# Splitting each unit of weights in two halves, with a wait for each half

## The diff under test

Each unit is split in two instructions on each engine: the first half of its tiles, then the last half, and each has its own event. TensorE waits before a tile for the half that holds it. The transfer into a raw slot waits for the second half of the unit three before. Nothing else differs; the matmuls and their order are the same.

```diff
--- before.py
+++ after.py
@@ -208,6 +208,11 @@
             _, tiles, cols = units[n]
             return [x[n % SPLIT_SLOTS][:, 0:tiles * cols].rearrange("p (t c) -> p t c", c=cols) for x in (w_hi, w_lo)]
 
+        def unit_halves(n):
+
+            _, tiles, cols = units[n]
+            return slice(0, tiles // 2 * cols), slice(tiles // 2 * cols, tiles * cols)
+
 
         class Soft:
             def __init__(self, name, scope):
@@ -377,18 +382,20 @@
                         e.wait_ge(*s.at(event))
                     emptied[k] = []
 
-            def take(u):
-                if u not in split_seen:
-                    split_seen.add(u)
-                    e.wait_ge(*w_lo_full.at(u))
-                return parts(u)
+            def take(u, t):
+
+                part = u, 2 * t // units[u][1]
+                if part not in split_seen:
+                    split_seen.add(part)
+                    e.wait_ge(*w_lo_full.at(part))
 
             def half_F(u, m, x, k0, bk):
-                w, (_, tiles, cols) = take(u), units[u]
+                w, (_, tiles, cols) = parts(u), units[u]
                 if m == 0:
                     clear(bk)
                 ps = half(bk).rearrange("p (m n) -> p m n", n=S)
                 for t in range(tiles):
+                    take(u, t)
                     for i, (wi, ai) in enumerate(PASSES):
                         mm = e.matmul(ps[:, m, :], w[wi][:, t, m * P:(m + 1) * P], x[ai][:, k0 + t, :],
                                       start=t == 0 and i == 0, stop=t == tiles - 1 and i == 2)
@@ -872,11 +880,11 @@
 
                 while split[0] <= min(n, len(units) - 1):
                     u = split[0]
-                    _, tiles, cols = units[u]
                     if u >= SPLIT_SLOTS:
                         e.wait_ge(*psum_full.at(("unit", u - SPLIT_SLOTS)))
                     e.wait_ge(*raw_full[u % RAW_SLOTS].at(u))
-                    e.activation(w_hi[u % SPLIT_SLOTS][:, 0:tiles * cols], raw[u % RAW_SLOTS][:, 0:tiles * cols], ACT.Copy).then_inc(*w_hi_full.next(u))
+                    for k, sl in enumerate(unit_halves(u)):
+                        e.activation(w_hi[u % SPLIT_SLOTS][:, sl], raw[u % RAW_SLOTS][:, sl], ACT.Copy).then_inc(*w_hi_full.next((u, k)))
                     split[0] += 1
 
             def turned_hi(dst, block, key, tiles, t0, banks, gain=None):
@@ -1261,11 +1269,10 @@
             def lo_to(n):
                 while split[0] <= min(n, len(units) - 1):
                     u = split[0]
-                    _, tiles, cols = units[u]
-                    size = tiles * cols
-                    h, l = w_hi[u % SPLIT_SLOTS][:, 0:size], w_lo[u % SPLIT_SLOTS][:, 0:size]
-                    e.wait_ge(*w_hi_full.at(u))
-                    e.tensor_tensor(l, raw[u % RAW_SLOTS][:, 0:size], h.bitcast(F32), ALU.subtract).then_inc(*w_lo_full.next(u))
+                    for k, sl in enumerate(unit_halves(u)):
+                        h, l = w_hi[u % SPLIT_SLOTS][:, sl], w_lo[u % SPLIT_SLOTS][:, sl]
+                        e.wait_ge(*w_hi_full.at((u, k)))
+                        e.tensor_tensor(l, raw[u % RAW_SLOTS][:, sl], h.bitcast(F32), ALU.subtract).then_inc(*w_lo_full.next((u, k)))
                     split[0] += 1
 
             def lower(lo, src, hi, event):
@@ -1846,7 +1853,7 @@
                     u = loaded[0]
                     src, tiles, cols = units[u]
                     if u >= RAW_SLOTS:
-                        e.wait_ge(*w_lo_full.at(u - RAW_SLOTS))
+                        e.wait_ge(*w_lo_full.at((u - RAW_SLOTS, 1)))
                     e.dma_start(raw[u % RAW_SLOTS][:, 0:tiles * cols].rearrange("p (t c) -> p t c", c=cols), src).then_inc(*raw_full[u % RAW_SLOTS].next(u))
                     loaded[0] += 1
```

## What the kernel has to compute

```python
D_MODEL = 1024; SEQ = 256; DEPTH = 4; FFN_HIDDEN = 2816
def swiglu(x, w_gate_up, w_down):
    g, u = jnp.split(x @ w_gate_up, 2, axis=-1)
    return (jax.nn.silu(g) * u) @ w_down
...
for i in range(DEPTH):
    y = mixer(h, ...)                                   # attention or gated linear attention
    h = layer_norm(DN_ALPHA * h + y, ln1_g[i], ln1_b[i])
    h = layer_norm(DN_ALPHA * h + swiglu(h, ffn_w_gate_up[i], ffn_w_down[i]), ln2_g[i], ln2_b[i])
```

## Where the time went without the edit

| what | value |
|---|---|
| time, median of 3 runs | 2105.27 us (2103.59 to 2106.41) |
| profiled execution, its own time | 2110.19 us |
| span of the profiled execution | 2108.4 us |
| TensorE (PE) busy | 1951.5 us, 93% |
| TensorE weight loads (PEld) busy | 1770.7 us, 84% |
| VectorE (DVE) busy | 1152.1 us, 55% |
| ScalarE (ACT) busy | 881.2 us, 42% |
| mean granted TensorE clock | 0.967 of full speed |
| transfers | 344.57 MB, mean 163 GB/s |

### One profiled run, no edit

The page is one execution under the profiler, slowest core; times in us unless marked ns, Lnnn a source line. Parts: engine busy times, 40 slices in busy tenths (PEclk is TensorE's granted clock), DMA queues, the critical chain, the costliest instruction groups (busy, mean ns, idle before and its releaser), DMA issues.

```text
span 2108.4 us, 29951 instructions
## 1 busy us (share of the span) xinstructions
PE 1951.5 (93%) x13026; PEld 1770.7 (84%) x13026; DVE 1152.1 (55%) x1292; ACT 881.2 (42%) x1121; POOL 40.8 (2%) x61
## 2 busy tenths in 40 slices
PE   6899999979999977999999899999998998998998
PEld 4778997758998876899788899889977886987996
DVE  3556545555554665545556555464546856645553
ACT  2454443442443353444345344244435534434442
POOL 0000000000000000000000000000000000000000
PEclk9999999988999998999999999999999998999999
DMA  5645554532655632555473455455546324625552
GB/s 188 207 139 160 180 182 160 183 120 100 206 186 188 209 125 80 165 187 189 158 253 109 141 186 186 167 173 185 192 146 205 111 85 147 237 92 170 180 180 80
DMA packets 245960, 344.57 MB, mean 163 GB/s; under 512 B 9581, under 2 KB 211949, under 8 KB 245830
## 3 DMA queue, kind: packets, MB, share of 16 engines
q1 hardware_dynamic: 244816, 341.95, 49.1%
q10 hardware_dynamic: 918, 0.63, 0.1%
q0 software_dynamic: 96, 0.08, 0.0%
HBM read 341.51 MB, written 1.13 MB: 163 GB/s over the span
## 4 chain that ended last, share of the span: by engine, by line
PE 58%; DVE 10%; ACT 6%; issue 2%; DMA 2%; POOL 1%; SPq 1%; POOLq 0%; ACTq 0%
PE bank L393 30%; PE bank L407 25%; DVE w_lo L1268 4%; ACT w_hi L879 3%; PE bank L421 1%; DMA w_raw<-a_w_qkv 1%; ACT c_p L976 1%; PE bank L554 0%; DMA w_raw<-c_w_qkv 0%; SPq L1881 0%; DVE work L1358 0%; PE bank L544 0%; ACT a_p L976 0%; DVE resid L1361 0%; POOL stats L1788 0%
## 5 line engine op out<-in xcount | busy, mean ns | idle before, releaser
L1268 DVE TENSOR_TENSOR w_lo<-w_raw,w_hi 128x2048 fp32r<-128x2048 f32 (+1 forms) x309 | 698.7, 2262 | 640.1 <-ACT w_hi L879 639.5
L879 ACT ACTIVATE w_hi<-w_raw 128x2048 fp32r<-128x2048 f32 (+1 forms) x309 | 582.4, 1891 | 517.6 <-PE bank L393 234.1
L393 PE MATMUL bank<-xT_hi,w_hi 128*128 128x256 f32 x2496 | 716.2, 287 | 2.8 <-ACT b_silu_r L1079 2.8
L393 PE MATMUL bank<-xT_lo,w_hi 128*128 128x256 f32 x2496 | 710.1, 284 | 0.0
L393 PE MATMUL bank<-xT_hi,w_lo 128*128 128x256 f32 x2496 | 709.8, 284 | 0.0
L393 PEld LDWEIGHTS bank<-xT_hi,w_hi 128*128 128x128 f32 x2496 | 483.2, 194 | 13.6 <-issue 8.9
L393 PEld LDWEIGHTS bank<-xT_lo,w_hi 128*128 128x128 f32 x2496 | 483.2, 194 | 0.2
L393 PEld LDWEIGHTS bank<-xT_hi,w_lo 128*128 128x128 f32 x2496 | 482.9, 193 | 0.0
L407 PE MATMUL bank<-w_hi,xT_hi 128*128 128x256 f32 (+2 forms) x656 | 227.7, 347 | 51.2 <-DVE work L1315 17.3
L407 PE MATMUL bank<-w_lo,xT_hi 128*128 128x256 f32 (+2 forms) x656 | 222.6, 339 | 0.0
L407 PE MATMUL bank<-w_hi,xT_lo 128*128 128x256 f32 (+2 forms) x656 | 222.0, 338 | 0.0
(11 more groups left out here) (277 smaller groups left out, 1830.2 us busy)
## 6 DMA issues: line engine op xcount, KB each, us to landing
w_raw<-ffn_w_gate_up SPq DMA_DIRECT2D x88, 1024.0 KB, 5.1
w_raw<-ffn_w SPq DMA_DIRECT2D x66, 1024.0 KB, 5.1
w_raw<-ffn_w_down SPq DMA_DIRECT2D x44, 1024.0 KB, 4.8
w_raw<-a_w_qkv SPq DMA_DIRECT2D x24, 1024.0 KB, 5.9
w_raw<-w_in SPq DMA_DIRECT2D x18, 1024.0 KB, 5.0
w_raw<-b_w_in SPq DMA_DIRECT2D x12, 1024.0 KB, 5.0
w_raw<-c_w_qkv SPq DMA_DIRECT2D x12, 1024.0 KB, 5.1
w_raw<-a_w_o SPq DMA_DIRECT2D x8, 1024.0 KB, 4.8
```

Of the source, the lines that this page charges most:

```text
L393: mm = e.matmul(ps[:, m, :], w[wi][:, t, m * P:(m + 1) * P], x[ai][:, k0 + t, :], start=t == 0 and i == 0, stop=t == tiles - 1 and i == 2)
L879: e.activation(w_hi[u % SPLIT_SLOTS][:, 0:tiles * cols], raw[u % RAW_SLOTS][:, 0:tiles * cols], ACT.Copy).then_inc(*w_hi_full.next(u))
L1268: e.tensor_tensor(l, raw[u % RAW_SLOTS][:, 0:size], h.bitcast(F32), ALU.subtract).then_inc(*w_lo_full.next(u))
```

## A guess before measuring

The prediction took TensorE, busy 93% of the span, to bound the kernel. Gains of 11 us from its direct waits and 7 us from other pairs, less 2 us, made 16 us off 2105: 2089 us, range 2076 to 2102.

## Timing with the edit

Faster: a run takes 1.4% less time than it did.

| what | before | after |
|---|---|---|
| time, median of 4 runs each | 2104.43 us | 2075.86 us (2072.97 to 2077.36) |
| ratio, 95% interval | | 0.9861 (0.9848 to 0.9873) |
| profiled execution, its own time | 2110.19 us | 2075.87 us |
| its span | 2108.4 us | 2074.1 us |
| TensorE busy / span less busy | 1951.5 / 156.9 us | 1941.2 / 132.9 us |

The kernel became 28.6 us faster by the medians, 1.4%. (The median before is of the three runs named ahead and a fourth.) The two profiled executions differ by 34.3 us of span, so what follows shows where, and overstates how much.

What follows compares the result with a forecast made beforehand.

Steps and rivals of the forecast that it cites:

- half of the other pairs' gain struck out: Chain's other 20 copy-subtraction pairs, followed by softmax steps or a transfer: 0.7 us each, 14 us, half taken, 7 us.
- the price of 2 us: Longer subtractions where an engine works alone in the chain: some 15 subtractions, 2 us lost in all.
- The term for TensorE's early start: TensorE's 11 direct waits for the split, 14.2 us: first tile 1.9 us sooner, about 1.3 us kept each, some 11 us.
- The added waits in TensorE's queue: In the feed-forward stages, where TensorE runs without a break at 120 ns a matmul, the added waits should cost nothing.
- The rival built on them: 309 added waits cost some 60 ns each without slack, 18 us, plus 8 from delayed softmax: 2115 us; slower 0.08.
- The price of the second instruction: Splitting each unit costs 0.17 us of ScalarE and 0.14 us of VectorE, counting only where one works alone in the chain.

## Review

### Why the prediction was right in direction and too small

The forecast was 2089 us, a gain of 16 us, with 2076 us as its lower bound; measured were 2075.86 us, a gain of 28.6 us.

**The main cause.** The gain is the overlap of ScalarE's copy with VectorE's subtraction of the same unit of weights. Before, the subtraction waited for the whole copy; 4.24 us from the start of the one to the end of the other became 3.45 us. Above all it acts where these pairs stand in VectorE's queue ahead of the norm that closes a stage, and so delay the next stage's input. With the copy in one instruction again, and the subtraction still in halves, the gain fell to 4 us; with halves only in the first four units of each stage, 48 of 309, it was 17 us. In the profiles the stretches around the eleven stage boundaries, each from 30 matmuls before the first with weights of the next stage to 130 behind it, became 17.3 us shorter with the change, and 17.1 us shorter with those 48 units alone.

**The step that failed: half of the other pairs' gain struck out.** Beside TensorE's direct waits, the forecast counted 20 pairs of copy and subtraction at 0.7 us, 14 us, and took half of it, 7 us, "because another path takes over". With TensorE's earlier start taken away again, so that only this term and the price of 2 us were left, the gain was 26 us, with what the clock gave, and not 5. No other path takes over at the stage boundaries, where VectorE's queue is the path itself. The chain before shows it there: copy, subtraction, residual sum, statistics, subtraction, one behind the other. The size of a pair was nearly right, 0.7 us forecast and 0.70 and 0.79 us measured at two boundaries. The count was, too: about 29 copies stood in the chain before (54.8 us at 1.91). Where only subtractions stood in it there was nothing to gain: well inside differential attention the chain took 42.2 us before from one exponential to the fourth after it (762.99 to 805.18 us) and 42.5 us after (744.42 to 786.88 us), but no copy was in it there in either kernel, so these are not among the pairs counted. The 29 pairs with a copy, at 0.70 to 0.79 us each, make 20 to 23 us, an estimate, beside 24.0 us less idle time in the profiles.

**The term for TensorE's early start was too large.** The forecast put 11 us of the 16 on TensorE's 11 direct waits for the split, because the first tile comes 1.9 us sooner. With the halves kept but every wait of TensorE moved back to the whole unit, TensorE waited 11.8 us for the subtraction instead of 4.9, and the kernel took 2077.43 instead of 2075.86 us, a difference inside the intervals. That kernel's profile has 7.2 us more idle time and 6.3 us less busy time than the change as it is, at a clock of 0.977 instead of 0.974, and its stretches at the boundaries are 5.3 us longer; so the start was worth 2 us as the kernels ran, and perhaps 7 to 9 at an equal clock (the one run of that kernel at 0.973 took 2084.56 us); 11 was too large either way. One term too large and one too small partly cancelled, and that the sum came as near as 16 us is in part luck.

**A term was missing: TensorE's clock.** In the profiled executions 24.0 of the 34.3 us are less idle time and 10.3 us are less busy time for the same 13026 matmuls, and the mean granted clock is 0.974 where it was 0.967. All of the less busy time lies in the windows with stage boundaries (clock 0.91 to 0.93 in differential attention, 0.93 to 0.96 between two feed-forward stages; 1.00 before and after in the bodies). With shorter pauses TensorE spent less time at the lower of its two levels. That holds for the sum and not for each pause: behind differential attention the pause in front of the feed-forward stage was 0.8 us shorter, and the same matmuls around it took 24.6 us after and 24.0 us before. The Trainium skill, "TensorE: Matmul & The Clock Gate", section "What's actually happening", has the same two levels, 1.2 and 2.4 GHz, with the lower one as that of an idle engine; the trace agrees in that a lower mean clock stands only in windows with idle time. No run here set the clock by itself, so how much of the 28.6 us it gave back is read from two profiles and not isolated. With halves in the first four units of each stage alone the busy time was 8.3 us less, with the second four alone 1.2 us less, and with all but the first eight 1.3 us more.

**What was right.** The added waits in TensorE's queue cost nothing: 816 matmuls in 97.91 us in both kernels. The rival built on them, that each of the 309 breaks the stream for some 60 ns and the kernel takes 2115 us, did not come about; no row had stood behind the 60 ns.

**The price of the second instruction.** By the length of the instructions it was as forecast, 0.15 us on VectorE and 0.18 us on ScalarE a unit for 0.14 and 0.17. By the engines' busy time it was half of that, 20.3 and 29.1 us over 309 units, 0.07 and 0.09 us each, since two in a row overlap: a pair of halves takes 2.36 us on VectorE where the whole took 2.29. So the whole unit was ready 0.79 us sooner, a little more than the 0.7 forecast. The Trainium skill, "VectorE: DVE Perf Modes", section "The TRN2 errata", says that both engines pay a fixed extra latency per instruction, so that many small tiles pay it many times; the trace agrees in that an instruction has a fixed part, with 1221 ns for half of what takes 2293 ns, and shows about half of it hidden when the next instruction follows at once. Here the 49 us of added engine time (20.3 and 29.1 us) bought 29 us of kernel time, as the two engines are busy for 57% and 44% of the span.

**What stays open.** The halves outside the first eight units gave 7 us; which of the mixers' waits that is was not separated. Nor was the effect of a slot for raw weights coming free 0.8 us sooner, which lets the next transfer start sooner: no run changed it alone, and halves in the first four units bring it too. It may count in front of differential attention. There the closing stretch became 1.4 us shorter and the 270 matmuls behind it 4.1 us; with the first four units alone in halves those took 1.1 us less, with the second four alone 3.3 us less, and a transfer of 9.80 us that stood in the chain before is not in it after.

### What to carry to other kernels

Where two engines work on the same tile in sequence, splitting the tile in two hides the first engine's second half behind the second engine's first half (here 0.79 of 4.24 us); it costs a fixed amount per instruction and pays where the pair lies on the chain, not where the engines have slack. Look not only at who waits for the pair's output, but at what stands behind it in the second engine's queue: here the norm at the stage boundary did, TensorE's direct waits held 14.2 us and the change gave 28.6. Count TensorE's clock in when its pauses get shorter: in the profiles here 10 of 34 us came as less busy time for the same matmuls.

### What the runs showed of the hardware

- TensorE was busy for 1941.2 us instead of 1951.5 with the same instructions, and for 1934.9 us in the kernel that waits for whole units. Idle time was 132.9 us with the change and 140.1 us in that kernel, so the two end within 1 us of span of each other by different sums. Why the one that waits longer has the higher clock (0.976 or 0.977 in three of its four runs, 0.973 or 0.974 in all four of the change) was not found out.
- A wait for a semaphore between two matmuls that is already fulfilled cost nothing that can be seen: 120.0 ns a matmul (97.91 us / 816) with 17 more of them in the stretch or without.
- A second instruction of the same kind right behind the first cost less than its length says: subtracting 128x1024 took 1221 ns, two in a row 2.36 us, and 128x2048 in one 2293 ns; the copy, 1048 ns, about 2.0 us and 1914 ns.
